# A hybrid convolution and attention layer on eight cores: modulation rows in two PSUM banks, spectra moved behind them, two projection pieces interleaved

## The edit

The four modulation rows use banks 6, 7, 7, 6 instead of 6 alone, and the column sets banks 6, 6, 7, 6 instead of 7. Rows 0 to 3 are now issued together, then the taps, two column sets, one spectrum, rows 4 and 5, the third column set and the next two spectra. The fourth spectrum, with its bank pair changed, stands between the pieces. Pieces 0 and 1 are run tile by tile in turn over all eight tiles, instead of four tiles of one and then four of the other, twice. ScalarE copies the second row ahead of the later decay factors; VectorE's scalings and splits are reordered to match.

```diff
@@ -654,16 +654,16 @@
 
                 g, kh = divmod(j, 2)
                 place = arrived(pe, "mod", j)
-                if kh == 0 and g:
-                    pe.wait_ge(s_mrowc, g)
-                strips(bank(6), place, kh).then_inc(s_used, 1)
+                if j == 4:
+                    pe.wait_ge(s_mrowc, 2)
+                if j == 6:
+                    pe.wait_ge(s_mod, 1)
+                strips(bank(ROW_BANK[g]), place, kh).then_inc(s_used, 1)
 
             def mod_columns(g):
                 pe.wait_ge(s_mrowc, g + 1)
-                if g >= 2:
-                    pe.wait_ge(s_mod, g - 1)
                 for i in range(4):
-                    o = 7 * HALF + 2 * (4 * g + i)
+                    o = COL_BANK[g] * HALF + 2 * (4 * g + i)
                     mm = mmul(ps[:, o:o + 2], mrow[:, g, i * P:(i + 1) * P], vcol("sel", 0, 2), start=True, stop=True)
                 mm.then_inc(s_mcol, 1)
 
@@ -672,7 +672,7 @@
                 if i:
                     pe.wait_ge(s_tap, 2 * i)
                 if i == 2:
-                    pe.wait_ge(s_kdev, 3)
+                    pe.wait_ge(s_kdev, 4)
                     pe.wait_ge(s_w4b, 16)
                 if i == 3:
                     pe.wait_ge(s_nv, 2)
@@ -693,7 +693,7 @@
                 if b == 2:
                     pe.wait_ge(s_tap, 4)
                 if b == 3:
-                    pe.wait_ge(s_kdev, 2)
+                    pe.wait_ge(s_kdev, 3)
                 if b == 4:
                     pe.wait_ge(s_mod, 3)
                 if b >= 5:
@@ -721,18 +721,17 @@
             pe.wait_ge(s_fsin, 3)
             taps(0)
             mod_rows(1)
+            mod_rows(2)
+            mod_rows(3)
+            taps(1)
+            mod_columns(0)
+            mod_columns(1)
             kdft(0)
-            mod_rows(2)
-            mod_columns(0)
-            taps(1)
-            mod_rows(3)
-            kdft(1)
-            mod_columns(1)
-            kdft(2)
             mod_rows(4)
             mod_rows(5)
-            kdft(3)
             mod_columns(2)
+            kdft(1)
+            kdft(2)
 
             def token_sums():
 
@@ -766,21 +765,19 @@
                     mm.then_inc(s_up, 1)
 
 
-            for s in range(2):
-                pe.wait_ge(s_kdev, (1, 4)[s])
-                for k in range(4):
+            for k in range(KT):
+                for s in range(2):
+                    if k == 0:
+                        pe.wait_ge(s_kdev, s + 1)
                     pe.wait_ge(s_hlo, k + 1)
                     piece(s, k)
-                    if s == 0 and k == 1:
-                        mod_rows(6)
-                        mod_rows(7)
-                    if s == 0 and k == 2:
-                        mod_columns(3)
-            taps(2)
-            for s in range(2):
-                for k in range(4, KT):
-                    pe.wait_ge(s_hlo, k + 1)
-                    piece(s, k)
+                if k < 2:
+                    mod_rows(6 + k)
+                if k == 2:
+                    kdft(3)
+                    mod_columns(3)
+                if k == 4:
+                    taps(2)
             for s in range(2, 2 * NB):
                 if s == 2:
                     kdft(4)
@@ -1138,7 +1135,7 @@
 
             def row_out(g):
                 act.wait_ge(s_used, 2 * g + 2)
-                copy(mrow[:, g, :], bank(6)).then_inc(s_mrowc, 1)
+                copy(mrow[:, g, :], bank(ROW_BANK[g])).then_inc(s_mrowc, 1)
 
             def window(b):
                 func(kspec[:, b, 0, :], dl[:, :], ACT.Exp, scale=vcol("lag", b)).then_inc(s_twin, 1)
@@ -1181,21 +1178,21 @@
                 func(sq2[:, k % 3, C:NT - T], ho[:, k, :], ACT.Square).then_inc(s_sq2, 1)
 
             row_out(0)
+            row_out(1)
             for b in range(4, NBLK + 1):
                 window(b)
             spectrum_out(0)
-            row_out(1)
+            row_out(2)
+            piece_hi(0)
+            token_hi(0)
+            piece_hi(1)
             spectrum_out(1)
-            row_out(2)
-            token_hi(0)
-            piece_hi(0)
             token_hi(1)
             spectrum_out(2)
             token_hi(2)
+            token_hi(3)
+            row_out(3)
             spectrum_out(3)
-            token_hi(3)
-            piece_hi(1)
-            row_out(3)
             for k in range(4, KT):
                 token_hi(k)
             act.wait_ge(s_xc, 16)
@@ -1407,7 +1404,7 @@
             def mod_take(g, n, k0):
 
                 dve.wait_ge(s_mcol, g + 1)
-                o = 7 * HALF + (0 if n == KT else 2 * 4 * g)
+                o = COL_BANK[g] * HALF + (0 if n == KT else 2 * 4 * g)
                 for s in range(2):
                     ins = tt(mod[:, k0:k0 + n, s], ps[:, o + s:o + 2 * n:2], vcol("bmod", k0, n), ALU.add)
                 return ins
@@ -1451,24 +1448,23 @@
                           op0=ALU.add, op1=ALU.mult)
             ins.then_inc(s_mod, 1)
             dve.wait_ge(s_mod, 1)
-            for k in range(3):
+            for k in range(4):
                 scaled(k)
             mod_take(2, 4, 0).then_inc(s_mod, 1)
             dve.wait_ge(s_mod, 2)
+            piece_lo(0)
             token_lo(0)
-            piece_lo(0)
-            scaled(3)
-            for k in range(1, 4):
-                token_lo(k)
             piece_lo(1)
+            token_lo(1)
+            token_lo(2)
             scaled(4)
+            token_lo(3)
+            scaled(5)
             mod_take(3, 4, 4).then_inc(s_mod, 1)
             dve.wait_ge(s_mod, 3)
-            scaled(5)
-            scaled(6)
-            token_lo(4)
-            scaled(7)
-            for k in range(5, KT):
+            for k in range(4, KT):
+                if k + 2 < KT:
+                    scaled(k + 2)
                 token_lo(k)
             tap(4)
             tap(5)
@@ -1847,7 +1843,9 @@
 
 
 
-KD_BANK = (0, 2, 4, 2, 6, 6, 6, 6, 6)
+KD_BANK = (0, 2, 4, 4, 6, 6, 6, 6, 6)
+ROW_BANK = (6, 7, 7, 6)
+COL_BANK = (6, 6, 7, 6)
 
 KV_BANK = (0, 1, 2, 3, 4, 6, 7)
 KT_BANK = (0, 2, 6, 2)
```

## The program it belongs to

```python
mx = (silu(c) @ w_mod + b_mod)
sh1, sc1, g1, sh2, sc2, g2 = split(mx, 6)
hx = modulate(rmsnorm(x, g_norm1), sh1, sc1)      # h * (1 + sc1) + sh1
px = hx @ w_in
...
def hyena_branch(ph, conv_h, filt, hy_skip, w_h_out):
    x0, x1, v = split(dwconv(ph, conv_h), 3, axis=-1)
    u = x1 * v
    return (x0 * (bidir_fft_conv(u, filt) + u * hy_skip)) @ w_h_out
# filt: sin layers over positions, times w4, times (exp(-t * deltas) + 0.05)
```

## Where the time went without the edit

| | us |
|---|---|
| median of 3 runs | 600.55 (597.54 to 601.74) |
| profiled execution | 598.15 |
| its span on the slowest core (core 3) | 596.4 |
| TensorE (PE) busy | 550.3 (92%) |
| VectorE (DVE) busy | 408.4 (68%) |
| ScalarE (ACT) busy | 216.5 (36%) |
| GpSimd (POOL) busy | 144.3 (24%) |
| chain that ended last | PE 77%, DVE 14%, DMA 4%, ACT 2% |
| PE's longest waits from 0 to 160 us | 6.6 for the first load, 4.1 for DVE wlo, 3.1 for ACT sq |

### One profiled run, no edit

One profiled execution on the slowest core, in us unless ns is written; L12 is line 12 of the kernel. 1 busy time (PEld: TensorE's weight loads), 2 busy tenths in 40 slices (PEclk: granted clock), 3 DMA queues, 4 the chain that ended last, 5 costly groups with the idle time before them and its releaser, 6 DMA issues.

```text
span 596.4 us, 6494 instructions; the slowest of 8 cores (587.5 to 596.4 us)
## 1 busy us (share of the span) xinstructions
PE 550.3 (92%) x2484; PEld 395.5 (66%) x2484; DVE 408.4 (68%) x605; ACT 216.5 (36%) x256; POOL 144.3 (24%) x86
## 2 busy tenths in 40 slices
PE   3987999999999999899996899999997868999996
PEld 1434677778888888688885464555465656788885
DVE  3477865577579996314998478832149975988984
ACT  5575333010000200422110244434375375777761
POOL 0050044314234432002444100081168320000000
PEclk9997999999999999999999989999999797999999
DMA  8995642010610314498732699988779698999920
GB/s 230 340 343 175 173 154 112 30 71 0 213 71 4 138 71 126 159 294 302 282 142 70 187 336 343 341 294 287 256 221 321 249 300 313 313 330 344 351 114 36
DMA packets 21265, 125.80 MB, mean 211 GB/s; under 512 B 2161, under 2 KB 4337, under 8 KB 7410
## 3 DMA queue, kind: packets, MB, share of 16 engines
q1 hardware_dynamic: 19504, 120.62, 59.5%
q10 hardware_dynamic: 1730, 4.76, 2.8%
HBM read 124.85 MB, written 0.52 MB: 210 GB/s over the span
## 4 chain that ended last, share of the span: by engine, by line
PE 77%; DVE 14%; DMA 4%; ACT 2%; issue 2%; POOL 0%; SPq 0%; DVEq 0%; ACTq 0%; POOLq 0%
PE ps L752 15%; PE ps L753 15%; PE ps L754 15%; PE ps L843 9%; PE ps L890 4%; DVE mrg L1773 2%; PE ps L649 2%; PE ps L624 2%; PE ps L641 2%; PE ps L958 2%; PE ps L932 2%; DVE raw_lo L1754 2%; DMA a_b<-in_bias 1%; PE ps L702 1%; PE ps L703 1%
## 5 line engine op out<-in xcount | busy, mean ns | idle before, releaser
L1754 DVE TENSOR_TENSOR raw_lo<-raw,raw_hi 128x2048 fp32r<-128x2048 f32 x37 | 85.8, 2322 | 12.4 <-ACT raw_hi L1114 11.9
L1114 ACT ACTIVATE raw_hi<-raw 128x2048 fp32r<-128x2048 f32 x41 | 78.5, 1914 | 26.5 <-PE ps L754 26.5
L843 PE MATMUL ps<-raw,ho 128*128 128x512 f32 x144 | 66.4, 604 | 1.7 <-DMA raw<-in_w 1.7
L752 PE MATMUL ps<-h_hi,whi 128*128 128x512 f32 x128 | 53.1, 415 | 4.1 <-DVE wlo L1439 4.1
L890 PEld LDWEIGHTS ps<-ho,raw 128*128 128x128 f32 x384 | 48.8, 196 | 10.1 <-issue 9.9
L890 PE MATMUL ps<-ho,raw 128*128 128x130 f32 (+1 forms) x384 | 49.7, 289 | 5.9 <-DVE x L1644 3.3
L843 PEld LDWEIGHTS ps<-raw,ho 128*128 128x128 f32 x144 | 26.4, 192 | 37.9 <-issue 33.6
L753 PE MATMUL ps<-h_lo,whi 128*128 128x512 f32 x128 | 50.8, 397 | 0.0
L754 PE MATMUL ps<-h_hi,wlo 128*128 128x512 f32 x128 | 50.8, 397 | 0.0
L752 PE MATMUL ps<-whi,h_hi 128*128 128x512 f32 x112 | 43.7, 390 | 0.0
L754 PE MATMUL ps<-whi,h_lo 128*128 128x512 f32 x112 | 43.6, 389 | 0.0
(11 more groups left out here) (251 smaller groups left out, 1057.8 us busy)
## 6 DMA issues: line engine op xcount, KB each, us to landing
raw<-in_w SPq DMA_DIRECT2D x99, 1024.0 KB, 10.5
mod_w<-in_w SPq DMA_DIRECT2D x8, 1024.0 KB, 20.4
xr<-in_xc SPq DMA_DIRECT2D x8, 512.0 KB, 13.1
a_b<-in_bias ACTq DMA_DIRECT2D x8, 320.0 KB, 9.5
xr<-in_xc SPq DMA_DIRECT2D x1, 1024.0 KB, 12.0
modr<-in_gbias ACTq DMA_DIRECT2D x1, 1024.0 KB, 14.0
w_sb<-in_w SPq DMA_DIRECT2D x1, 768.0 KB, 11.5
ho<-in_xc SPq DMA_DIRECT2D x1, 632.0 KB, 14.9
```

The costliest lines, as they stand in the source:

```text
L752: mmul(o, a_hi, b_hi, start=start, stop=False)
L843: mm = mmul(o, x[:, k0 + k, :], place[:, k * width:(k + 1) * width], start=start and k == 0, stop=stop and k == n - 1)
L1114: return nc.scalar.activation(o, i, f, **kw)
L1754: tt(raw_lo[SLOT[WHERE[kind, i]]][:, :], place[:, :], hi_place(kind, i)[:, :].bitcast(F32), ALU.subtract).then_inc(s_lod, 1)
```

## Expected

TensorE, hardly idle from 30 to 85 us, was taken to set the time. First product 2 us later plus 1.9 us of spectrum behind it, 3.5 to 4 us in sum, gave 604 us, range 600 to 608.5.

## On the chip

New time over old: 1.0076, so slower.

The changed kernel took 603.29 us (median of 13 runs) against 598.45 us of the kernel before (13 runs beside them): a ratio of 1.0076, 95% interval 1.0058 to 1.0094. By the ratio it is 4.5 us slower (0.0076 of 598.45); the two medians are 4.8 us apart.

A forecast was written before the change was run, and what follows sets the result against it.

The forecast's parts named there:

- The gain from rows in two banks: Modulation rows stop taking turns in one bank: third column set ready about 45 us, not 51; first piece's ACT cast stops waiting.
- The tap gates VectorE: VectorE's fourth decay tap, ahead of the modulation take, waits for the second spectrum: released at 43.80 us before, now near 47.2 us.
- From the tap to the first product: On VectorE: tap, take, aff 2.2 us, four scalings 4.9, small take 0.5, wlo and h_lo 2.4; first product near 57.2 us.
- The fourth spectrum adds 1.9 us behind the start: On TensorE, the fourth spectrum, formerly ahead of the wait, runs between the pieces: 1.9 us more work behind the first product's start.
- Interleaving adds no work: Taking the first two pieces in turn adds no TensorE work; it delays the first convolution, which the token sums cover.
- The sum reaches the end: TensorE is busy without a gap to 200 us behind this stretch, so the 3.5 to 4 us loss reaches the kernel's end.
- The low clock after a wider gap: Way to over 1% slower: further loss, such as a longer low-clock stretch after a wider idle gap; 608 us, chance 0.18.

## Afterwards

### Why the prediction was right, and where its terms were off

The prediction was 604 us, slower but within 1%, and the change measured 603.29 us, 0.76% slower. The main cause: VectorE's fourth decay tap stood ahead of all that VectorE makes for the first product, and the change moved the spectrum that frees the tap's buffer behind two modulation rows and two column sets more. The tap started 4.8 us later (48.3 instead of 43.5 us), and with it the take, aff and the scalings. Moving only this tap behind two scalings took the ratio from 1.0076 to 1.0016 and the first product from 58.2 to 55.2 us. The second cause is the fourth spectrum, which had filled idle time and now stood among the products: put back ahead of them, it gave back 1.6 us of TensorE time. The third is the interleaving of the first two pieces, 0.7 us. At the start of the token sums, behind these pieces, the three make up the loss of 5.6 us but for rounding: the first product 3.2 us late, then 1.6 us and 0.7 us. Both edits together (the tap behind two scalings, the spectrum ahead of the pieces), with the pieces still interleaved, brought the ratio to 0.9990 (0.9958 to 1.0022), but about 2.3 us of that came from the clock: the first twelve products ran at the full pace, as they had not in the kernel before.

- *The gain from rows in two banks: right.* The third column set was forecast near 45 us instead of 51 us, with the cast of the first piece's weights no longer behind it. On core 3 the set ended at 45.3 us, and the cast started at 45.77 instead of 52.50 us. From the start of the tap to the first product it took 9.9 us instead of 11.5 us, which made the first product 3.2 us late and not 4.8 us.
- *The tap gates VectorE: right in kind, the term too small.* The prediction put its delay at 3.4 us (43.80 to 47.2 us on core 3). Core 3 did reach it at 47.22 us, but that core had begun its first row 1.2 us earlier than in the profile before; over six cores the delay was 4.8 us. What was left out is the transfer of the rows: taken one behind the other, the early rows caught up with their weights, and TensorE waited 1.0 us for them on average, up to 1.55 us, where it had waited for none before. That is 1.0 of the missing 1.4 us.
- *From the tap to the first product: right.* Forecast 10.0 us from the rows of tap, take, scalings, wlo and h_lo; measured 9.9 us.
- *The fourth spectrum adds 1.9 us behind the start: right, slightly high.* Among the products it takes 1.7 us, and putting it back gave 1.6 us. The stretch from the first product to the token sums grew by 2.4 us (30.2 to 32.6 us), and the rest is the next step.
- *Interleaving adds no work: this step missed, by little.* It was put at nothing. With the pieces apart the stretch behind the first twelve products took 26.7 us instead of 27.4 us in one pair of profiles and 26.7 us instead of 27.5 us in another. Each return from another operation costs the first product some tenths (0.50 us against 0.39 us, and a start 0.34 us instead of 0.23 us ahead of the next), and interleaving splits one pair of rows into two interruptions; and the weight load of the fifth tile, which now comes sooner behind the last column set, waits 0.46 us for h_lo. That this is the whole of it was not tried.
- *The sum reaches the end: this step missed.* The loss at the token sums was 5.6 us, not 3.5 to 4, and it held until 250 us, as forecast for a stretch without gaps. Behind that, part was given back: 4.1 us were left at the end of the own chunks, 3.3 us at the end of the gates, 2.9 us of mean span. In the own chunks TensorE's wait for VectorE's x went from 3.1 to 2.0 us on average, about 1.0 of these 1.5 us; the rest was not traced to a line. That is one execution of each: over ten executions of the changed kernel the mean span of all eight cores was 596.8 us, against 592.9 us in 27 of the kernel before taken at another time, 3.9 us more. How much is given back is therefore not settled better than 1.7 to 2.7 us. The time is that of the slowest core and rose by 4.5 us. So terms too small and a step that ignored slack behind them offset each other, and it is partly luck that the total was closer than its parts.
- *The low clock after a wider gap, named as the way to over 1% slower: it did not decide.* The gap before the first product grew from 4.15 to 7.13 us, but the first twelve products took 5.2 us in both kernels, most of them 0.43 us apart. But the same way to a larger loss opened elsewhere: in a second profile of the changed kernel two cores fell to a granted clock of 0.68 between 35 and 51 us, right behind waits of 2.85 and 2.44 us for row weights, and came to their first product near 64 us. The two executions that could be compared on that chip took 607.5 and 608.2 us, 1.3% and 1.5% above the kernel before there. With the fourth tap moved behind two scalings one core did the same behind a wait of 2.55 us, so the rows' transfers, which TensorE had not waited for before the change, are a risk of their own.

### What to carry to other kernels

Before an operation is moved back in one engine's order, look at what it releases: a buffer two steps ahead in another engine's in-order queue can hold up work there that has nothing to do with it, and an operation that must wait belongs behind work that is ready. Work that fills an idle gap is free; moved behind the gap it costs its length (1.6 to 1.7 us here). Reordering that adds no instructions can still cost: each interruption of a run of products took some tenths. Compare landmarks over several cores, as one core's start differs by a microsecond or two from run to run. Compare a stretch with the products at the low clock left out, as their number differed from core to core. And expect an early loss to shrink where a later stage has slack.

### What the runs showed of the hardware

**The clock and a gap filled with work.** In the changed kernel TensorE was idle for 7.13 us before the first product, and on core 3 the granted clock was 0.56 between 51 and 62 us:

```profile
51.00:62.00 11.00, 4.86 (x12) 3.80 (x12) 9.39 (x10) 7.03 (x7) 0.00 (x0) 0.56 0.05 19
```

With the tap moved behind two scalings and the spectrum ahead of the pieces, the gap was cut into waits of 0.98, 1.21 and 0.95 us with two spectra between them, and the same stretch of that core ran at 1.00; on all eight cores the first twelve products ran at the full pace:

```profile
51.00:62.00 11.00, 9.24 (x40) 5.34 (x44) 10.20 (x11) 6.79 (x7) 0.00 (x0) 1.00 0.28 95
```

From the first product to the token sums it took 28.6 us, against 30.6 us with the spectrum ahead of the pieces alone (its gap was 3.97 us), and 1.9 of these 2.0 us lie in the first twelve products (2.9 against 4.8 us, with 6 to 12 of them at the slow pace). A granted clock of 1.00 is the 2.4 GHz level, the slow products ran at the 1.2 GHz level: a start every 0.43 us against every 0.23 us. The Trainium skill, in "TensorE: Matmul & The Clock Gate", section "What's actually happening", says that the throttled state is the default and that activity lifts it; these two windows agree.

**VectorE beside GpSimd.** Four scalings of 128x1024 took 4.87 us in the changed kernel, at 49.45 us on core 3, behind GpSimd's last addition to the tap (48.06 to 49.31 us). With the tap moved ahead of the third of them, the same four took 2.91 and 3.48 us. GpSimd's additions to the tap ran beside them, and the one that began 0.23 us behind the second pair took 2.16 us instead of 1.26 us:

```profile
43.85 1.26 POOL L573 TENSOR_TENSOR tap_t<-tap_t,skip_t 1x512 f32<-1x512 f32 x1 [1.83 <-DVE tap_t L1417]
45.21 0.68 POOL L569 TENSOR_SCALAR skip_t<-skip_row,v_sb 1x512 f32<-1x512 f32 x1
49.57 2.16 POOL L573 TENSOR_TENSOR tap_t<-tap_t,skip_t 1x512 f32<-1x512 f32 x1 [3.67 <-DVE tap_t L1417]
```

So VectorE took 1.5 us longer with GpSimd work on a single partition beside it. The Trainium skill, in "SBUF — State Buffer", section "SBUF: two separate sides", says that a VectorE operation with two SBUF inputs and a GpSimd operation that reads SBUF take one shared pair of ports in turn, each for its whole instruction. The lengthening of both fits that; no run here took the GpSimd operations away, so the link is argued and not shown.
